# Distance tables and head biases of a decoder trunk, built during the first up projection and read back by transfer

## The chip, the cores and the metric

The kernel runs on one core of one Trainium2 chip. The metric is the time of one execution in microseconds, the median of several. The core has TensorE (PE in the profile; its weight loads are PEld), VectorE (DVE), ScalarE (ACT), GpSimd (POOL) and SyncE (SP), which issues most transfers. Each engine runs its own instructions in order and waits on semaphores.

## What is computed

A trunk of two layers on 1024 tokens of 1024 features: a short-convolution layer and a layer of dilated attention, each followed by a gated feed-forward part of 2816 features. The part that the change touches is the attention's bias:

```python
DILATED_GROUPS = ((128, 1), (512, 4), (2048, 16))
...
    delta = u + BLOCK - kk
    band = (delta >= 0) & (delta <= window // dilation)
...
    bias = -slopes[:, None, None] * (delta * dilation).astype(jnp.float32)[None]
    sc = jnp.where(valid[:, None, None], sc + bias, -jnp.inf)
...
    wts = jax.nn.softmax(jnp.stack(lses), axis=0)
```

The three branches are merged by their denominators, so one softmax over all keys gives the same: a key counts as often as branches hold it. The kernel therefore needs, for a query tile, the distance to each key, the negated logarithm of the count (a huge number where the count is zero), and per head `slope * distance + that`.

## The kernel before

All matrices are multiplied in three passes of high and low parts. VectorE makes the low part of each weight slice (its splits), ScalarE the high part. The stages follow each other: norm0, conv_in, conv_out, norm1, up0, down0, norm2, attention (attn), oproj, norm3, up1, down1, norm4.

up0 and up1 run 22 rounds (n = 0 to 21), each with seven products of sums of blocks in place of eight (p = 0 to 6), 12 matmuls a product. Eight PSUM banks are used in turn, so the second product of a round writes the bank of the first product of the round before, and TensorE waits there for u3_done, the sum third_gate<-second_up at L2837. At product p VectorE first makes the split that is needed five products later (up_low, L2381), then, in odd rounds at p = 1 one mix of hidden rows and in even rounds at p = 1 to 4 four of them (hid_mix, L2779 and L2784), at p = 5 and 6 the sums, at p = 0 of the next round the hidden rows (L2799, L2806). The mixes use two buffers in turn, and each waits until the last store of its buffer has landed. SyncE in a round loads the weights of two rounds ahead (load_set, L763, 1 MB of raw_up, released when VectorE has split the last product of the next round and GpSimd has made its sums), then stores the mixes (L782), then the hidden rows (L771, L774). GpSimd makes four weight sums a round (weight_sums, L3391).

Attention takes 8 pairs of heads in 16 steps of one query tile each, 8 per head; the last pair changes head every four steps. Per step TensorE makes scores, VectorE adds the bias and takes the maximum (negated_scores, L3062), ScalarE takes the exponential (L2194), TensorE turns the result, and so on. Between the steps stand the projections of the next pair. The first pair's projections (lines L1538) have nothing to stand between. There SyncE loads the next weights, stacks the keys (k_stack), loads again and stacks the queries (q_stack, L959), while ScalarE's queue spills the residual rows (x_spill, 4 MB, L2075) out of the way.

Before the first step VectorE builds, from GpSimd's iota (L3447), the distances, the counts of three window groups and the logarithms (L2972 to L2999), in the rows that scores and bias will use. The bias of a head is one buffer of 1024 columns, made in two halves at each change of head (head_bias, L3037; last_bias, L3049) after the last maximum of the head before, with a slope that is halved for each pair.

## Time and profile before

| | us |
|---|---|
| median of 3 runs | 2272.85 (2272.17 to 2273.74) |
| the profiled execution | 2273.41 |
| its span | 2271.6 |
| TensorE busy | 2216.3 |
| VectorE busy | 1687.8 |
| ScalarE busy | 962.3 |
| GpSimd busy | 485.1 |

A busy share is an average over all stages. In the timeline a row gives the start, the time taken, the engine, the line, the operation and in brackets how long the engine had stood before and what released it. A row with xN merges N instructions, so its time is from the first start to the last end.

### The profile page before, as it was taken

Reading aid. Unit: us, or ns where it says so; the run is one execution under the profiler, and the core shown is the slowest. Engines: PE = TensorE matmul, PEld = TensorE weight load, DVE = VectorE, ACT = ScalarE, POOL = GpSimd, SP = SyncE. Lnnn points to the kernel's source line nnn. Section 1 sums busy time; section 2 is a strip of 40 time slices with the busy share of each in tenths; the row PEclk is TensorE's granted clock in tenths of the full one; section 3 lists DMA queues with packets and bytes.
Section 4 is the critical chain, followed back from the end, with each engine's and each line's share of the span. In section 5 each row is a group of like instructions: output and inputs, shape, how many; then the busy total and the mean of one; then the engine's idle time right before and its main releaser. Section 6 shows DMA issues by size and latency. Waiting matters only on the chain. (4 is left out here: it accounts for less than half of the span.)

```text
span 2271.6 us, 31865 instructions
## 1 busy us (share of the span) xinstructions
PE 2216.3 (98%) x10604; PEld 1848.8 (81%) x10604; DVE 1687.8 (74%) x2529; ACT 962.3 (42%) x1758; POOL 485.1 (21%) x416
## 2 busy tenths in 40 slices
PE   7999998999999999999999999999899999999997
PEld 6888887888888888877888888888788888888886
DVE  6988769777777667797767666676877777776768
ACT  4322345322222243564566566565532222223453
POOL 5000026333333100251110011002533333310113
PEclk9999999999999999999999999999999999999999
DMA  5122242333333477635333233234133333338764
GB/s 158 38 56 56 96 155 61 102 108 98 111 98 112 157 265 241 204 122 161 84 85 84 67 73 83 57 107 144 50 113 107 102 104 105 103 108 281 246 227 171
DMA packets 246010, 278.24 MB, mean 122 GB/s; under 512 B 18528, under 2 KB 157792, under 8 KB 243808
## 3 DMA queue, kind: packets, MB, share of 16 engines
q1 hardware_dynamic: 242656, 264.84, 38.0%
q10 hardware_dynamic: 3200, 11.54, 1.5%
q8 instruction: 74, 1.21, 0.2%
q14 instruction: 80, 0.66, 0.1%
HBM read 202.40 MB, written 48.76 MB: 111 GB/s over the span
## 5 line engine op out<-in xcount | busy, mean ns | idle before, releaser
L1249 PE MATMUL banks<-xb_mid,up_split 128*128 128x512 f32 x2064 | 477.4, 390 | 1.5 <-DVE up_split L2381 1.5
L1249 PEld LDWEIGHTS banks<-xb_mid,up_split 128*128 128x128 f32 x2064 | 388.2, 188 | 82.5 <-DVE up_split L2381 1.9
L1338 PE MATMUL banks<-down_split 128*128 128x512 f32 x1848 | 423.0, 390 | 4.7 <-DVE down_split L2749 3.3
L1338 PEld LDWEIGHTS banks<-down_split 128*128 128x128 f32 x1848 | 345.4, 188 | 80.9 <-DVE down_split L2749 8.1
L1249 PE MATMUL banks<-xb_low,up_split 128*128 128x512 f32 x1584 | 368.8, 391 | 5.6 <-DVE xb_low L2309 2.0
L1249 PEld LDWEIGHTS banks<-xb_low,up_split 128*128 128x128 f32 x1584 | 298.1, 188 | 69.0 <-DVE up_split L2381 4.8
L2749 DVE TENSOR_TENSOR down_split<-down_raw,down_split 128x1024 fp32r<-128x1024 f32 x154 | 198.2, 1287 | 107.3 <-ACT down_split L1955 106.9
L1955 ACT CAST down_split<-down_raw 128x1024 fp32r<-128x1024 f32 x154 | 161.8, 1051 | 204.2 <-PE banks L1338 169.5
L3391 POOL TENSOR_TENSOR sums<-raw_up 128x512 f32<-128x512 f32 x88 | 117.3, 1336 | 482.3 <-DMA raw_up<-in_ffn_in_w 255.1
L1383 PE MATMUL banks<-x_hi,w_second 128*128 128x512 f32 x672 | 176.3, 394 | 0.0
L3062 DVE CUSTOM_DVE_ANT_0 scores<-banks,bias 128x896 f32<-128x896 f32 (+7 forms) x128 | 96.7, 756 | 78.8 <-PE banks L1420 63.5
L2381 DVE TENSOR_TENSOR up_split<-raw_up,up_split 128x512 fp32r<-128x512 f32 x132 | 134.0, 1019 | 18.5 <-ACT up_split L1710 18.5
L1710 ACT CAST up_split<-sums 128x512 fp32r<-128x512 f32 x176 | 108.6, 617 | 87.3 <-PE banks L1249 84.0
L2381 DVE TENSOR_TENSOR up_split<-sums,up_split 128x512 fp32r<-128x512 f32 x176 | 126.1, 719 | 18.9 <-ACT up_split L1710 18.9
L3428 POOL TENSOR_TENSOR raw_second<-raw_second,gains 128x1024 f32<-128x1024 f32 x26 | 51.5, 1983 | 401.1 <-DMA raw_second<-in_q_w 187.5
L1383 PEld LDWEIGHTS banks<-x_hi,w_second 128*128 128x128 f32 x672 | 120.5, 188 | 20.3
L1987 ACT ACTIVATE gate<-gate 128x512 f32<-128x512 f32 x44 | 27.9, 633 | 243.8 <-DVE gate L2845 243.8
L2784 DVE TENSOR_TENSOR hid_mix<-hid 128x512 f32<-128x512 f32 x88 | 69.0, 784 | 76.8 <-DMA hid_spill<-hid_mix 76.8
L3077 DVE TENSOR_TENSOR pt<-banks,pt 128x896 fp32r<-128x896 f32 (+7 forms) x128 | 96.7, 755 | 29.1 <-ACT pt L2121 28.1
L2194 ACT ACTIVATE scores<-scores,neg_max 128x896 f32<-128x896 f32 (+7 forms) x128 | 100.6, 786 | 14.1 <-DVE neg_max L3062 13.7
L1710 ACT CAST up_split<-raw_up 128x512 fp32r<-128x512 f32 x132 | 81.0, 616 | 48.9 <-PE banks L1249 44.6
L1449 PE MATMUL banks<-pt,v_split 128*128 128x256 f32 x576 | 99.6, 299 | 0.1
(227 smaller groups left out, 3607.8 us busy)
## 6 DMA issues: line engine op xcount, KB each, us to landing
raw_up<-in_ffn_in_w SPq DMA_DIRECT2D x88, 512.0 KB, 5.0
down_raw<-in_ffn_out_w SPq DMA_DIRECT2D x154, 256.0 KB, 3.4
down_raw<-hid_spill SPq DMA_DIRECT2D x154, 256.0 KB, 4.1
hid_spill<-hid_mix SPq DMA_DIRECT2D x110, 256.0 KB, 4.9
down_second<-in_ffn_out_w SPq DMA_DIRECT2D x66, 256.0 KB, 3.3
k_stack<-k_parts SPq DMA_DIRECT2D x32, 512.0 KB, 6.2
hid_spill<-hid SPq DMA_DIRECT2D x44, 256.0 KB, 2.0
raw_up<-in_conv_in_w SPq DMA_DIRECT2D x18, 512.0 KB, 5.2
```

The costliest lines, as they stand in the source:

```text
L1249: mm = pe.matmul(bank(b_out), up_part(ph, p, a)[:, q * P:(q + 1) * P], block(RIGHT_OF[p], b)[:, q, :], start=(i == 0), stop=(i == len(pass ...
L1338: mm = pe.matmul(bank(b_out), side[:, a, 0, i * P:(i + 1) * P], side[:, b, 1, :], start=(p in (M3, M5, M1, M2) and first and j == 0), stop ...
L1383: mm = pe.matmul(bank(PROJ + pos % 2), w_split(chunk0["attn"] + c)[:, w, k * P:(k + 1) * P], a[:, k, h * HALF:(h + 1) * HALF], start=(i == ...
L1449: mm = pe.matmul(psum[:, OUT, 0:2 * P].rearrange("p (n q) -> p n q", n=2), att["v_split"][pair % 2][:, j, e, :], att["pt"][:, s % 2, :, j ...
L1710: act.copy(up_part(ph, p, 0), src).then_inc(up_hi.sem, 1)
L1955: act.copy(down_part(ph, q)[:, 0], down_raw[q % len(DOWN_AT)][:]) \
L2194: act.activation(att["scores"][:, s % 2, 0:n], att["scores"][:, s % 2, 0:n], ACT.Exp, bias=neg_max[:, s % 2:s % 2 + 1], scale=-1.0, accum_ ...
L2381: dve.tensor_tensor(up_part(ph, p, 1), src, f32(up_part(ph, p, 0)), ALU.subtract).then_inc(up_lo.sem, 1)
L2749: dve.tensor_tensor(down_part(ph, q)[:, 1], down_raw[q % len(DOWN_AT)][:], f32(down_part(ph, q)[:, 0]), ALU.subtract) \
L3062: dve.tensor_tensor_reduce(out=att["scores"][:, s % 2, 0:n], in0=psum_row(SCORE + apart(s, last), n), in1=att["bias"][:, SEQ - n:SEQ], sca ...
L3077: dve.tensor_tensor(att["pt"][:, s % 2, 1, 0:n], psum_row(PROB, n), f32(att["pt"][:, s % 2, 0, 0:n]), ALU.subtract) \
L3391: pool.tensor_tensor(weight_sum(out_), a, b, op).then_inc(summed.sem, 1)
```

## The change

Seven things change.

1. The tables are built by VectorE in up0. Its rounds 3 to 13 get 22 parts: six for the tables, then one for each of the 16 heads. Odd rounds get two or three parts, at p = 2, 3 and 4, even rounds one, at p = 3, behind the mix of that product.
2. A head's part makes one table of 1024 columns with a constant slope into one of two buffers (head_table), and waits from the third head on until the last store of its buffer has landed. SyncE stores it (bias_spill) behind the round's mixes and ahead of its hidden rows.
3. The tables and buffers lie where the residual rows are. These are stored before (x_keep, eight transfers behind the loads of round 1) and loaded back in rounds 15 to 18, two tiles in each. norm2's first additions on VectorE and GpSimd wait for that.
4. GpSimd's iota moves from the start of attention to before the weight sums of round 2.
5. The bias in attention has two buffers, one per head of a pair, and is loaded: both before the third projection load in the opening, then one for each head behind the stacking of its keys, after the last maximum that reads the buffer.
6. VectorE waits for the landing in place of making the two halves.
7. The slope tile and its semaphores go.

```diff
-        slope = keep("slope", [2])
...
-               "neg_log": at(204, "neg_log", [SEQ]), "bias": at(208, "bias", [SEQ]),
-               "dist": at(212, "dist", [SEQ], F16), "v_t": at(214, "v_t", [HALF]),
+               "bias": at(204, "bias", [2, SEQ]), "v_t": at(214, "v_t", [HALF]),
                "o_second": at(216, "o_second", [P]), "o_sum": at(216.5, "o_sum", [P])}
-        dist_i = at(8, "dist_i", [SEQ], I32)
+        dist_i = at(112, "dist_i", [SEQ], I32)
+        neg_log = at(116, "neg_log", [SEQ])
+        window_bits = at(120, "window_bits", [SEQ], I32)
+        counted = at(124, "counted", [2, SEQ])
+        dist_f = at(132, "dist_f", [SEQ], F16)
+        head_table = at(136, "head_table", [2, SEQ])
...
+        x_keep = nc.dram_tensor("x_keep", (TT, P, D), F32, kind="Internal").ap()
+        bias_spill = nc.dram_tensor("bias_spill", (2 * PAIRS, P, SEQ), F32, kind="Internal").ap()
...
+        kept, x_back = sem("kept"), sem("x_back")
+        bias_out = [sem(f"bias_out{i}") for i in range(2)]
+        bias_in = [sem(f"bias_in{e}") for e in range(2)]
...
+        TABLE_SETS, TABLE_PARTS, TILES_BACK = range(3, 14), 6, {15: (0, 1), 16: (2, 3), 17: (4, 5), 18: (6, 7)}
+
+        def table_parts(n):
+
+            before = 4 * ((n - 3) // 2) + (3 if n % 2 == 0 else 0)
+            return before, {2: 0, 3: 1, 4: 2} if n % 2 and n < 13 else {2: 0, 3: 1} if n % 2 else {3: 0}
...
                 if layer == 0:
                     load_set(up, layer, 0)
                 load_set(up, layer, 1)
+                if layer == 0:
+                    for t in range(TT):
+                        sp.wait_ge(*x_new_right.at("norm1", t + 1))
+                        sp.dma_start(x_keep[t], resid[:, t, :]).then_inc(kept, 16)
...
+                        before, places = table_parts(n)
+                        for j in range(before, before + len(places)):
+                            if j >= TABLE_PARTS:
+                                head = j - TABLE_PARTS
+                                sp.wait_ge(*bias_made.at("up0", head + 1))
+                                sp.dma_start(bias_spill[head], head_table[:, head % 2, :]) \
+                                    .then_inc(bias_out[head % 2], 16)
+                    if layer == 0 and n in TILES_BACK:
+                        for b in range(2):
+                            sp.wait_ge(bias_out[b], 16 * PAIRS)
+                        sp.wait_ge(kept, 16 * TT)
+                        for t in TILES_BACK[n]:
+                            sp.dma_start(resid[:, t, :], x_keep[t]).then_inc(x_back, 16)
                     store_hidden(up, n)
...
+            def load_bias(r, e):
+
+                moving, fixed = r
+                if fixed:
+                    sp.wait_ge(*max_done.at("attn", moving * STEPS + (fixed * STEPS - (1 - e) * TT)))
+                    if not isinstance(moving, int):
+                        sp.sem_inc(held_sp, 1)
+                rows = bias_spill.rearrange("h p n -> (h p) n")
+                sp.dma_start(att["bias"][:, e, :], rows[bass.ds(moving * (2 * P) + (2 * fixed + e) * P, P), :]) \
+                    .then_inc(bias_in[e], 16)
+
...
-            for pos in range(2, 5):
+            for pos in range(2, 4):
                 load_projection(pos, 0)
+            sp.wait_ge(*xt_turned.at("norm2", TT))
+            for e in range(2):
+                load_bias((0, 0), e)
+            load_projection(4, 0)
             stack_first()
             with sp.Fori(0, PAIRS // 2 - 1) as g:
                 for pp in range(2):
                     load_projection(6 + 3 * pp, g)
                     load_projection(7 + 3 * pp, g)
                     stack_keys((g * 2, pp + 1), 0)
+                    load_bias((g * 2, pp + 1), 0)
                     load_projection(8 + 3 * pp, g)
                     stack_queries((g * 2, pp + 1), 0)
                     stack_keys((g * 2, pp + 1), 1)
+                    load_bias((g * 2, pp + 1), 1)
                     stack_queries((g * 2, pp + 1), 1)
             load_row_block("oproj", o_w[0], 0)
...
+                if ph == "norm2":
+                    dve.wait_ge(x_back, 16 * TT)
...
+            def table_part(j):
+
+                if j == 0:
+                    distances()
+                    window_counts(0)
+                elif j < 3:
+                    window_counts(j)
+                elif j == 3:
+                    masked_logs()
+                elif j < TABLE_PARTS:
+                    log_of(j - 2)
+                else:
+                    head = j - TABLE_PARTS
+                    if head >= 2:
+                        dve.wait_ge(bias_out[head % 2], 16 * (head // 2))
+                    dve.scalar_tensor_tensor(out=head_table[:, head % 2, :], in0=dist,
+                                             scalar=2.0 ** (-(head % 2 + 1) / 2 - head // 2), in1=logs,
+                                             op0=ALU.mult, op1=ALU.add).then_inc(bias_made.sem, 1)
...
+                    if layer == 0 and n in TABLE_SETS:
+                        before, places = table_parts(n)
+                        if p in places:
+                            table_part(before + places[p])
...
-            def head_bias(moving, fixed, e, part):
-
-                cols = slice((1 - part) * HALF, (2 - part) * HALF)
-                dve.wait_ge(*slope_ready.at("attn", moving + (fixed + 1)))
-                dve.scalar_tensor_tensor(out=bias[:, cols], in0=dist[:, cols], scalar=slope[:, e:e + 1],
-                                         in1=neg_log[:, cols], op0=ALU.mult, op1=ALU.add) \
-                   .then_inc(bias_ready.sem, 1)
-                dve.wait_ge(*bias_ready.at("attn", moving * 4 + (4 * fixed + 2 * e + part + 1)))
-                if e and part:
-
-                    dve.tensor_scalar(slope[:], slope[:], 0.5, None, ALU.mult) \
-                       .then_inc(slope_ready.sem, 1)
-
-            def last_bias(e, part, count):
...
-                    in1=att["bias"][:, SEQ - n:SEQ], scale=1.0, scalar=3e38,
+                    in1=att["bias"][:, place(s, last)[1], SEQ - n:SEQ], scale=1.0, scalar=3e38,
...
-                        if s + 1 in (HT, TT, TT + HT):
-                            dve.wait_ge(*max_done.at("attn", steps + (s + 1)))
-                            for part in range(1 if s + 1 == HT else 2):
-                                biases += 1
-                                last_bias(place(s + 1, last)[1], part, biases)
+                        if s + 1 == HT:
+                            dve.wait_ge(bias_in[1], 16 * PAIRS)
...
-                    other_head = s + 1 in (TT, STEPS)
-                    if other_head:
-
-                        dve.wait_ge(*max_done.at("attn", steps + (s + 1)))
-                        head_bias(moving, fixed + (s + 1) // STEPS, (s + 1) // TT % 2, 0)
+                    if s + 1 in (TT, STEPS):
+                        dve.wait_ge(bias_in[(s + 1) // TT % 2],
+                                    moving * 16 + 16 * (fixed + (s + 1) // STEPS + 1))
...
-            distances()
-            window_counts(0)
-            window_counts(1)
...
-            head_bias(0, 0, 0, 0)
-            head_bias(0, 0, 0, 1)
             project((0, 0), 5, OPENING)
+            dve.wait_ge(bias_in[0], 16)
...
+                    if ph == "up0" and n == 2:
+                        pool.wait_ge(kept, 16 * TT)
+                        pool.wait_ge(*sq2_done.at("norm1", TT))
+                        pool.wait_ge(*xn_ready.at("norm1", TT))
+                        pool.iota(dist_i[:], pattern=[[-1, SEQ]], base=SEQ - P, channel_multiplier=1) \
+                            .then_inc(dist_ready.sem, 1)
...
-            pool.wait_ge(*down_lo.at("down0", 2 * QN))
-            pool.iota(dist_i[:], pattern=[[-1, SEQ]], base=SEQ - P, channel_multiplier=1) \
-                .then_inc(dist_ready.sem, 1)
```

The order of VectorE in round 7 of up0, from the mix at p = 1 to the first two sums of p = 5. up_split is a split, raw_up the weights, sums the weight sums, head_table the new table. Before:

```order
L2784 TENSOR_TENSOR hid_mix_119<-hid 128x512
L2381 TENSOR_TENSOR up_split<-sums,up_split 128x512 x2
L2381 TENSOR_TENSOR up_split<-raw_up_90,up_split 128x512 x2
L2833 TENSOR_TENSOR second_up<-first_up,banks 128x512
L2837 TENSOR_TENSOR third_gate<-second_up,banks 128x512
L2839 TENSOR_TENSOR second_up<-second_up,banks 128x512
```

After:

```order
L2837 TENSOR_TENSOR hid_mix_119<-hid 128x512
L2434 TENSOR_TENSOR up_split<-sums,up_split 128x512
L2897 SCALAR_TENSOR_TENSOR head_table<-dist_f,neg_log 128x1024
L2434 TENSOR_TENSOR up_split<-sums,up_split 128x512
L2897 SCALAR_TENSOR_TENSOR head_table<-dist_f,neg_log 128x1024
L2434 TENSOR_TENSOR up_split<-raw_up_90,up_split 128x512
L2897 SCALAR_TENSOR_TENSOR head_table<-dist_f,neg_log 128x1024
L2434 TENSOR_TENSOR up_split<-raw_up_90,up_split 128x512
L2951 TENSOR_TENSOR second_up<-first_up,banks 128x512
L2955 TENSOR_TENSOR third_gate<-second_up,banks 128x512
```

Three heads stand between the four splits and ahead of the sums.

The order of SyncE in the same place, from the loads of the weights for two rounds ahead, through the mixes of the rounds 6 and 7, to the next loads. Before (round 7, then the start of round 8):

```order
L763 DMA raw_up_91<-in_ffn_in_w 128x8x128 x2
L782 DMA hid_spill<-hid_mix_119 128x512
L774 DMA hid_spill<-hid 128x512
L763 DMA raw_up_90<-in_ffn_in_w 128x8x128 x2
L782 DMA hid_spill<-hid_mix_118 128x512
```

After:

```order
L777 DMA raw_up_91<-in_ffn_in_w 128x8x128 x2
L796 DMA hid_spill<-hid_mix_119 128x512
L867 DMA bias_spill<-head_table 128x1024 x3
L788 DMA hid_spill<-hid 128x512
L777 DMA raw_up_90<-in_ffn_in_w 128x8x128 x2
L796 DMA hid_spill<-hid_mix_118 128x512
```

The tables' three stores stand behind the mix and ahead of the hidden rows.

The order of SyncE in the opening of attention: raw_second is the weights of a projection, k_stack and q_stack the stacked keys and queries. Before:

```order
L739 DMA raw_second<-in_q_w 128x8x128
L739 DMA raw_second<-in_kv_w 128x8x128 x2
L952 DMA k_stack<-k_parts 64x2048 x4
L739 DMA raw_second<-in_q_w 128x8x128
L959 DMA q_stack<-q_parts 64x512 x8
```

After:

```order
L753 DMA raw_second<-in_q_w 128x8x128
L753 DMA raw_second<-in_kv_w 128x8x128
L970 DMA bias<-bias_spill 128x1024 x2
L753 DMA raw_second<-in_kv_w 128x8x128
L995 DMA k_stack<-k_parts 64x2048 x4
L753 DMA raw_second<-in_q_w 128x8x128
L1002 DMA q_stack<-q_parts 64x512 x8
```

Two bias loads stand between the second and the third of the weight loads, ahead of both stacks.

## Rows read from the trace of the kernel before

**Rows 1.** The page's busy times: engine, busy us, share, instructions.

```profile
PE 2216.3 (98%) x10604; PEld 1848.8 (81%) x10604; DVE 1687.8 (74%) x2529; ACT 962.3 (42%) x1758; POOL 485.1 (21%) x416
```

**Rows 2.** Stretches: length, busy us by engine, granted clock, share and rate of transfers.

```profile
407.00:750.00 343.00, 343.00 (x1515) 284.02 (x1514) 253.35 (x334) 102.30 (x180) 104.69 (x72) 1.00 0.33 104
1060.00:1550.00 490.00, 482.31 (x2844) 419.06 (x2843) 341.20 (x877) 296.18 (x728) 37.59 (x21) 1.00 0.33 81
1022.00:1048.00 26.00, 23.64 (x103) 19.31 (x102) 23.13 (x27) 7.30 (x11) 3.38 (x2) 0.93 0.99 288
```

**Rows 3.** Timeline of rounds 8 and 9 of up0 (528 to 560 us).

```profile
529.40 8.49 SPq L782 DMA_DIRECT2D hid_spill<-hid_mix  x4
...
531.86 8.32 PE L1249 MATMUL banks<-xb_low,up_split 128*128 128x512 f32 x36
...
535.64 0.69 DVE L2784 TENSOR_TENSOR hid_mix<-hid 128x512 f32<-128x512 f32 x1 [4.47 <-DMA hid_spill<-hid_mix]
...
538.77 0.69 DVE L2837 TENSOR_TENSOR third_gate<-second_up,banks 128x512 f32<-128x512 f32 x1
...
540.02 11.04 PE L1249 MATMUL banks<-xb_mid,up_split 128*128 128x512 f32 x48
...
544.43 1.77 DVE L2806 TENSOR_TENSOR hid<-third_gate,first_up 128x512 f32<-128x512 f32 x1
...
547.93 1.01 SPq L763 DMA_DIRECT2D raw_up<-in_ffn_in_w  x2
...
548.43 0.68 DVE L2381 TENSOR_TENSOR up_split<-sums,up_split 128x512 fp32r<-128x512 f32 x1
...
548.99 1.18 SPq L782 DMA_DIRECT2D hid_spill<-hid_mix  x1
...
553.64 1.29 POOL L3391 TENSOR_TENSOR sums<-raw_up 128x512 f32<-128x512 f32 x1 [6.28 <-DMA raw_up<-in_ffn_in_w]
...
556.54 0.69 DVE L2833 TENSOR_TENSOR second_up<-first_up,banks 128x512 f32<-128x512 f32 x1 [4.04 <-PE banks L1249]
557.26 0.69 DVE L2837 TENSOR_TENSOR third_gate<-second_up,banks 128x512 f32<-128x512 f32 x1
...
559.06 1.30 PE L1249 MATMUL banks<-xb_mid,up_split 128*128 128x512 f32 x5
```

**Rows 4.** Time from issue to landing in round 9: raw_up loads, then stores.

```profile
DMA to landing us min/median/max: 4.0/4.6/5.2
...
hid_spill<-hid SPq DMA_DIRECT2D x1, 256.0 KB, 2.0
hid_spill<-hid_mix SPq DMA_DIRECT2D x1, 256.0 KB, 5.2
```

**Rows 5.** VectorE by form in the opening: count, busy, mean ns; then line 3037.

```profile
L2997 DVE TENSOR_SCALAR scores<-scores 128x1024 f32<-128x1024 f32 x2 | 1.4, 689 | 0.0
...
L2979 DVE SCALAR_TENSOR_TENSOR scores<-dist,scores 128x1024 f32<-128x1024 f16 x1 | 1.2, 1226 | 0.0
...
L3037 DVE SCALAR_TENSOR_TENSOR bias<-dist,slope,neg_log x30: 731/741/2268, 1048.5 to 1483.0; 128x512 f32<-128x512 f16 x30
```

**Rows 6.** The queue of x_spill from 1000 to 1070 us: packets, MB, share.

```profile
q10 hardware_dynamic: 1040, 4.19, 16.1%
```

**Rows 7.** Timeline of the opening of attention.

```profile
1024.58 3.42 PE L1538 MATMUL banks<-x_hi,w_second 128*128 128x512 f32 x8 [2.36 <-DVE x_lo L2253]
...
1049.32 0.44 PE L1555 MATMUL banks<-k_stack,q_stack 128*128 128x128 f32 x2 [0.42 <-DMA q_stack<-q_parts]
...
1049.91 0.60 ACT L2100 ACTIVATE q_parts<-banks 128x512 fp32r<-128x512 f32 x1 [4.01 <-DMA q_stack<-q_parts]
1050.52 1.28 ACT L2194 ACT_TABLE_LOAD   x1
...
1052.53 0.40 ACT L2194 ACTIVATE scores<-scores,neg_max 128x128 f32<-128x128 f32 x1 [0.73 <-DVE neg_max L3062]
```

**Rows 8.** Timeline of the last pair.

```profile
1505.85 0.44 PE L1115 MATMUL banks<-ident,resid 128*128 128x128 f32 x2 [0.73 <-DVE resid L3103]
```

92 lines of the change are left out of this document (40 added, 52 removed).

## Prediction

> **What bounds the kernel now.** Read the page's busy shares first: TensorE works 2216.3 of 2271.6 us [rows 1]. A saving counts only where it removes some of the 55 us in which TensorE stands, a cost only where it makes TensorE stand. Then read the windows by stage [rows 2]. From 407 to 750 us, in the first up projection, TensorE is busy for all of 343.00 us and VectorE for 253.4 (74%). In attention, 1060 to 1550 us, TensorE is busy 482.3 of 490, so 7.7 us can be won there at most, whatever VectorE is relieved of. The change takes VectorE work from a stage in which it cost TensorE little and puts it into one in which TensorE has never waited. So everything hangs on how near VectorE is to making it wait, and that is read from the timeline of two successive rounds of the up projection [rows 3].
>
> A round is 7 products of 12 matmuls; 36 matmuls pass from 531.86 to 540.02, so a product takes 2.72 us and a round 19.04. The printed rows are of rounds 8 (even) and 9 (odd). In both the late step is the sum third_gate<-second_up (L2837): it frees the bank that the second product of the next round writes. Round 8: that sum ends at 538.77 + 0.69 = 539.46, and the second product of round 9 starts at 540.02 + 2.72 = 542.74: a **margin of 3.3 us**. Round 9: 557.26 + 0.69 = 557.95 against 559.06 + 2.72 = 561.78: 3.8 us. Let E be how late VectorE comes to the sums of an even round compared with these rows, O the same for an odd one. TensorE stands once E passes 3.3 or O passes 3.8, and by the excess.
>
> How does lateness pass on? In round 9 VectorE has four splits of about 0.60 us to do after 548.43, then would be at 550.8, but starts its sums at 556.54, having waited for TensorE: **5.7 us are free in an odd round**, and O = E + added work - 5.7 if nothing else waits. In an even round there is a wait too, 4.47 us before 535.64, but it is not free time: it ends when a store of hid_mix lands, and that store is issued behind the loads of raw_up, which SyncE releases when VectorE has split the last product. If VectorE is late, the loads, the store and its landing are late by as much. So O is carried whole into the next E.
>
> **The added work in up0.** A single-input step over 128x1024 takes 0.69 us, a two-input one 1.23 [rows 5], each with 0.03 us to the next. Parts: distances and the first count 1.45; second count (two of each kind) 3.9; third 2.7; mask 1.95; each of two logs 1.95; a head 1.25. Round 3 gets 8.05 us, round 4 1.95, round 5 two logs and a head, 5.15, round 6 a head, rounds 7, 9 and 11 three heads (3.75), rounds 8, 10 and 12 one (1.25), round 13 two. In the even rounds the part stands behind the awaited mix and ahead of the sums, so it adds in full. Where a GpSimd sum runs beside a VectorE step with two SBUF inputs, that step takes 1.77 us in place of 0.68 (L2806 against the split at 548.43 [rows 3]). In the odd rounds a GpSimd sum starts at 553.64, when raw_up has landed, and now meets table work: 0 to 1.1 us, I take 0.5.
> - Round 3: O = 8.05 - 5.7 + 0.5 = 2.85. Round 4: E = 2.85 + 1.95 = 4.8, **TensorE stands 1.5 us**; E is 3.3 after it.
> - Round 5: O = 3.3 + 5.15 - 5.7 + 0.5 = 3.25. Round 6: E = 4.5, TensorE stands 1.2 us.
> - Round 7: the third head writes the buffer of the first and waits till its store has landed. That store stands in SyncE's queue behind 1 MB of raw_up and one hid_mix. The loads are issued at 547.93 and 548.4 and the second lands 5.2 us after its issue, 553.6; the 256 KB store issued at 548.99 lands 5.2 us later, 554.2, so 0.6 us behind the loads, though such a store alone takes 2.0 [rows 3, 4]. A table is 512 KB, so I put it 1.3 us behind, at 555.5. Then a head and a split: sums at 557.35, which is O = E + 0.8 = 4.1: TensorE stands 0.3. Round 8: E = 3.8 + 1.25 = 5.1, it stands 1.8 us. Rounds 9 to 12 repeat this: 3 x 2.1 = 6.3 us.
> - Round 13: O = 3.3 + 2.5 - 5.7 + 0.5 = 0.6; the lateness is gone.
>
> Sum for up0: 1.5 + 1.2 + 6.3 = **+9.0 us**. Bounds: without any overlap with GpSimd and with the store 0.9 us sooner, 1.0 + 0.7 + 3 x 1.15 = 5.2; with 1.1 us of overlap and the store 1 us later, 2.1 + 1.8 + 3 x 3.1 = 13.2. The stores of x_keep (4.19 MB, priced at the 11.3 us that x_spill's 4.19 MB took, 16.1% of a 70 us window [rows 6]) run beside the norm ahead of up0, before the second set's loads; iota moves to GpSimd there, about 1 us beside a VectorE that has splits to do. Together 0, at most +1. The 8 tiles come back 1 MB a round where the transfer share is 0.33 [rows 2]: 0.
>
> [...]
>
> **The opening of attention.** Fifteen table steps and two halves of a head bias leave VectorE, but between 1024.58 and 1049.32 TensorE waits for none of them. What it waits for is q_stack (0.42 us), then the exponentials: q_parts on ScalarE at 1049.91, a table load, exp ready at 1051.80, held by VectorE until 1052.53 [rows 7]. That 0.73 us can be saved. But the transfers are full from 1022 to 1048 (share 0.99 [rows 2]) and two bias loads, 1.05 MB, now enter SyncE's queue ahead of k_stack and q_stack. At x_spill's price they take 2.8 us; less 0.3 us of idle share, q_stack lands 2.5 us later, and exp starts 2.5 - 0.73 = **+1.8 us** later. Bounds: -0.7 (the loads find room) to +2.1.
>
> **The rest of attention.** 35 half biases (30 of them at L3037) of some 0.74 us leave VectorE [rows 5], 26 us of busy time. In the loop TensorE hardly waits. In the last pair it waits where a score came late behind a bias, as for 0.73 us at 1505.85 [rows 8]. I take **-1.2 us**, between 0 and -2.5. Each bias load waits for max_done behind a key stack that already waits for s_done; queued behind it are loads and q_stack, and q_lo_done, for which q_stack waits anyway, comes later. One table of 512 KB per 8 steps at a share of 0.33 hides.
>
> **Sum.** 9.0 + 1.8 - 1.2 = +9.6 us. The profiled execution took 2273.41 us (span 2271.6), 0.56 above the median, so 2273.4 + 9.6 - 0.6 = 2282.4.
>
> **Rivals.**
> - A, the store does not queue. If the first head's store lands before the third head is due, rounds 7 to 12 have O = 3.3 + 3.75 - 5.7 + 0.5 = 1.85 and E = 3.1, under the margin. Only 2.7 us of stalls in up0 stay: 2.7 + 1.8 - 1.2 = +3.3, 2276.1. For it: a store alone lands in 2.0 us. Against it: the 5.2 us of rows 4.
> - B, lateness is absorbed. If the 4.47 us wait of an even round is free time after all, E never passes 3.3, and up0 costs nothing: 0 + 1.8 - 1.2, about 2273.4; with the opening's best end 2270.9. Against it: the order in SyncE's queue.
> [...]
> **How the numbers follow.** Forecast 0.54, A 0.17, B 0.12, C 0.05, D 0.12. Within 0.2% of 2272.85 (2268.3 to 2277.4, what a measurement of this kernel can tell from no change) lie A and B: 0.30 with a little of the forecast's low side. Slower: 0.65. Faster: 0.05. The forecast's own bounds are 5.2 - 0.7 - 2.5 and 13.2 + 2.1 + 1, so 2274.8 to 2289.1; D adds its upper end, B and A the lower: 2272 to 2290.
>
> **What the profile after would show.** In the windows of up0 TensorE's busy time falls short of the window by about 9 us, in stands after rounds 4, 6, 8, 10 and 12, released by VectorE's third_gate sum; in odd rounds from 7 the third head's step stands behind a wait for a transfer. If these stands are there and smaller, the store's landing was mis-sized; if they are missing, the carrying-on of lateness is wrong. In the opening, q_stack's stand grows from 0.4 to about 3 us and the one before the second scores goes. If TensorE's busy sum moves instead, the clock decided.

## Result and the profile after

The changed kernel takes **2286.5 us** (median of 6 runs, 2283.41 to 2288.57) against 2273.22 us before (6 runs, 2271.22 to 2273.81): ratio **1.0057**, 95% interval 1.0046 to 1.0067. It is slower by 13.3 us. Timed a second time, beside the experiments, it took 2284.34 us against 2271.91, ratio 1.0054 (1.0040 to 1.0068). The forecast was 2282.4, the range 2272 to 2290.

The profiled execution took 2283.41 us (span 2281.6), 10.0 us more than the profiled one of before; it was the fastest of its six. The busy times of its page, which answer to [rows 1], say little:

```profile
PE 2218.6 (97%) x10604; PEld 1847.7 (81%) x10604; DVE 1678.5 (74%) x2501; ACT 962.2 (42%) x1758; POOL 486.7 (21%) x416
```

VectorE is relieved by 9 us in sum, TensorE is busy 2.3 us more and stands 7.7 us more. The windows by stage, which answer to [rows 2] and are set to the same work (length, busy us of PE, PEld, DVE, ACT, POOL, granted clock, share and rate of transfers), say where:

```profile
407.00:758.00 351.00, 345.04 (x1515) 283.44 (x1514) 286.28 (x365) 102.38 (x180) 105.00 (x72) 1.00 0.41 137
1031.00:1057.00 26.00, 23.66 (x101) 19.40 (x102) 8.07 (x9) 7.29 (x10) 1.90 (x1) 0.93 1.04 304
1069.00:1560.00 491.00, 480.92 (x2837) 417.62 (x2836) 315.37 (x837) 295.59 (x728) 37.71 (x21) 1.00 0.37 95
```

In the first up projection TensorE, busy for all of 343 us before, now stands for 6 of 351. In the opening VectorE falls from 23.1 to 8.1 us and TensorE's time does not move. In attention VectorE has 26 us less to do and TensorE stands more than before, 10.1 us in place of 7.7.

The list of waits in the first up projection (engine, who waits for whom, us in total, times, longest) names the two that are new:

```profile
DVE head_table L2897 <- DMA bias_spill<-head_table: 9.1, 3, 3.1
PE banks L1300 <- DVE third_gate L2955: 5.8, 5, 1.4
```

The timeline of rounds 8 and 9, which answers to [rows 3], shows both at work:

```profile
541.52 1.22 DVE L2837 TENSOR_TENSOR hid_mix<-hid 128x512 f32<-128x512 f32 x1 [4.15 <-DMA hid_spill<-hid_mix]
542.67 1.21 DVE L2897 SCALAR_TENSOR_TENSOR head_table<-dist_f,neg_log 128x1024 f32<-128x1024 f16 x1
...
546.32 0.69 DVE L2955 TENSOR_TENSOR third_gate<-second_up,banks 128x512 f32<-128x512 f32 x1
...
547.15 5.23 PE L1300 MATMUL banks<-xb_mid,up_split 128*128 128x512 f32 x22 [1.20 <-DVE third_gate L2955]
...
557.82 6.99 SPq L867 DMA_DIRECT2D bias_spill<-head_table  x3
...
563.23 1.23 DVE L2897 SCALAR_TENSOR_TENSOR head_table<-dist_f,neg_log 128x1024 f32<-128x1024 f16 x1 [3.09 <-DMA bias_spill<-head_table]
...
565.69 0.69 DVE L2955 TENSOR_TENSOR third_gate<-second_up,banks 128x512 f32<-128x512 f32 x1
```

Round 8: the awaited mix, then the head (1.2 us), and third_gate ends at 547.01 where TensorE was ready at 545.95: it stands 1.20 us. Round 9: the third head waits 3.09 us for the store of the first, issued at 557.82 behind 1 MB of raw_up. The transfers of that stretch, issue to landing (KB each, median us), answer to [rows 4]:

```profile
raw_up<-in_ffn_in_w SPq DMA_DIRECT2D x4, 512.0 KB, 4.7
bias_spill<-head_table SPq DMA_DIRECT2D x4, 512.0 KB, 3.9
hid_spill<-hid_mix SPq DMA_DIRECT2D x5, 256.0 KB, 4.6
```

**A table by stage.** A trace can be laid on another by counting matmuls: both kernels have 10604 of them in the same order, so the n-th of one is the n-th of the other, and the difference of their start times is how late the kernel is there. The table gives by how much this lateness grows in each stage, in us against the profiled execution of before; one line for each kernel of this study (the experiments follow).

| kernel | up0 | down0, norm2 | opening | loop | last pair, oproj | norm3 | up1, down1 |
|---|---|---|---|---|---|---|---|
| changed | +7.95 | +0.87 | -0.11 | +1.83 | +0.69 | -1.45 | +0.25 |
| changed, again | +9.27 | +0.96 | -0.07 | +1.76 | +0.08 | -1.47 | +0.18 |
| up0_alone | +9.80 | -0.11 | +1.61 | +0.67 | -0.41 | -1.50 | -0.17 |
| odd_rounds | +2.13 | +0.84 | +0.02 | +1.45 | +0.78 | -1.47 | +0.33 |
| four_tables | +3.03 | +0.85 | +0.51 | +1.57 | +2.23 | -1.51 | -0.22 |
| shifted_code | +8.99 | +0.85 | +0.02 | -0.21 | +0.68 | -0.19 | -0.01 |
| before_shifted | 0.00 | -0.02 | +0.16 | +1.91 | -0.46 | -1.44 | +0.64 |
| bias_twice | +9.50 | +0.89 | +2.48 | +1.83 | +2.37 | -0.41 | -0.18 |
| iota_last | +9.25 | -0.06 | +1.74 | +2.15 | -0.37 | -0.80 | +0.66 |
| mended | 0.00 | -0.08 | +1.37 | -0.51 | -0.22 | -1.42 | -0.15 |
| mended_later | 0.00 | +0.01 | -0.05 | -0.57 | -0.47 | -1.57 | -0.12 |

The column norm3 is not the change's: the kernel before with nothing but 12 idle instructions has the same -1.44. The profiled execution of before had a stretch of 3.4 us at half clock (granted 0.50, which is meant wherever half clock is named) at the very end of that norm, at 1641.8 us; the kernels with -1.4 to -1.6 have none at that place. The stage ahead of up0 is left out of the table: there the traces differ by up to 1.1 us either way, and mostly with the time at which the granted clock first rose to 1.00 (15.4 to 26.1 us).

Three things in it were not in the prediction. **Norm2, +0.9:** VectorE and GpSimd at the end of the norm, first before, then after:

```profile
1018.34 0.99 POOL L3447 IOTA dist_i<- 128x1024 int32 x1
1018.75 1.13 DVE L2368 TENSOR_SCALAR acc_tile<-resid,rstd 128x1024 f32<-128x1024 f32 x1
```

```profile
1026.19 4.20 POOL L3469 TENSOR_TENSOR raw_second<-raw_second,gains 128x1024 f32<-128x1024 f32 x2
1026.59 2.05 DVE L2421 TENSOR_SCALAR acc_tile<-resid,rstd 128x1024 f32<-128x1024 f32 x1
...
1029.91 1.06 PE L1109 MATMUL banks<-ident,acc_tile 128*128 128x128 f32 x8 [1.16 <-DVE x_lo L2304]
```

With the iota gone from there, GpSimd starts its scaling 1 us sooner, beside the last normalisation, which then takes 2.05 us in place of 1.13, and TensorE stands 1.16 (iota_last below, with the iota back, has -0.06 in that column). **The loop, +1.8:** VectorE stands twice at the start of the 2nd and of the 3rd pass, with nothing to wait for that the profile shows ("issue"); here the 2nd pass:

```profile
1192.80 0.69 DVE L3111 CUSTOM_DVE_ANT_0 scores<-banks,bias 128x512 f32<-128x512 f32 x1 [2.37 <-issue]
...
1196.67 0.16 DVE L3135 RECIPROCAL rden<-den 128x1 f32<-128x1 f32 x1 [2.31 <-issue]
```

Before, the first of these was there (2.19 us at 1184.53) and the second was not. **The last pair, +1.1 of its sum:** the bias load is queued ahead of the second o_w load, which GpSimd and VectorE need first (in the second trace of the same kernel TensorE's stand at this place is 1.17 us in place of 1.76, so the sum there is +0.08):

```profile
1466.97 2.02 SPq L970 DMA_DIRECT2D bias<-bias_spill  x1
...
1469.03 2.39 SPq L753 DMA_DIRECT2D raw_second<-in_o_w  x1
...
1476.47 1.90 POOL L3469 TENSOR_TENSOR raw_second<-raw_second,gains 128x1024 f32<-128x1024 f32 x1 [33.09 <-DMA raw_second<-in_o_w]
...
1479.48 1.23 DVE L2293 TENSOR_TENSOR w_second<-raw_second,w_second 128x1024 fp32r<-128x1024 f32 x1 [4.08 <-ACT w_second L1662]
```

### The profile page after: what moved, and what is told of

It reads as the page before. It is cut to its first block and busy times, and to the rows that moved or that the text cites. A ratio compares the mean times of both kernels' runs of the same rounds, so it can differ in the third digit from the quotient of the medians.

```text
span 2281.6 us, 31892 instructions
## 1 busy us (share of the span) xinstructions
PE 2218.6 (97%) x10604; PEld 1847.7 (81%) x10604; DVE 1678.5 (74%) x2501; ACT 962.2 (42%) x1758; POOL 486.7 (21%) x416
## 5 line engine op out<-in xcount | busy, mean ns | idle before, releaser
L2188 ACT ACTIVATE resid<-banks,rden 128x64 f32 (+1 forms) x128 | 40.2, 314 | 142.1 <-PE banks L1514 141.9
```

## Experiments

### Why up0 costs 8 to 10 us

**No work in even rounds (odd_rounds).**

```diff
-TABLE_SETS, TABLE_PARTS, TILES_BACK = range(3, 14), 6, {15: (0, 1), 16: (2, 3), 17: (4, 5), 18: (6, 7)}
+PARTS_OF = {3: 2, 5: 2, 7: 3, 9: 3, 11: 3, 13: 3, 15: 3, 17: 3}
+TABLE_SETS, TABLE_PARTS, TILES_BACK = tuple(PARTS_OF), 6, {18: (0, 1), 19: (2, 3, 4), 20: (5, 6, 7)}
 def table_parts(n):
-    before = 4 * ((n - 3) // 2) + (3 if n % 2 == 0 else 0)
-    return before, {2: 0, 3: 1, 4: 2} if n % 2 and n < 13 else {2: 0, 3: 1} if n % 2 else {3: 0}
+    return sum(c for m, c in PARTS_OF.items() if m < n), {2 + i: i for i in range(PARTS_OF[n])}
```

> The changed kernel with the table and head steps in odd rounds of the first up projection alone: two parts in rounds 3 and 5, three in 7, 9, 11, 13, 15 and 17, none in an even round; the 8 tiles come back in rounds 18 to 20. Everything from the second half of the down projection on is as in the changed kernel. My theory (3.3 us of margin in even rounds, 5.7 us free in odd ones, lateness carried through the even round): round 3 has 5.35 us of work, round 5 4.65, under 5.7; from round 9 each pair adds at most 0.8 to 1.2 us of lateness through the third head's wait for its store, which stays under the margin until round 15 or 17. TensorE's stands of 1.44, 0.93, 1.20, 1.16 and 1.09 us after rounds 4 to 12 go; up0 is 0 to +0.7 us against the kernel before instead of +7.9, so the whole is 7 to 8 us shorter than the changed kernel, 2275.5 to 2276.5. Rival 1 (every table step slows TensorE a little wherever it stands, since it shares SBUF or the transfers): up0 keeps 5 us or more of its +7.9. Rival 2 (lateness is absorbed in even rounds): up0 at 0 and VectorE's sums in even rounds no later than in the kernel before, where my theory has them later from pair to pair.

Measured: 2277.6 us (11 runs), ratio 1.0021 (1.0012 to 1.0030), 7 to 9 us under the changed kernel. The stands after rounds 4 to 12 are gone, so rival 1 falls. But up0 keeps 2.13 us where 0.7 at most were expected. The margin says why. It is the time from the end of the sum third_gate<-second_up to the start of the second product of the next round, which waits for it, read for each round from the timeline:

| round | 7 | 8 | 9 | 10 | 11 | 12 | 13 | 14 | 15 | 17 | 19 |
|---|---|---|---|---|---|---|---|---|---|---|---|
| before | 3.8 | 3.3 | 3.8 | 3.7 | 3.8 | 3.8 | 3.8 | 1.6 | 3.8 | 3.8 | 3.8 |
| changed | 0.1 | 0.1 | 0.1 | 0.1 | 0.1 | 0.1 | 3.8 | 2.0 | 3.8 | 3.8 | 3.8 |
| four_tables | 3.1 | 1.1 | 3.8 | 2.5 | 3.8 | 2.3 | 3.8 | 1.8 | 3.8 | 3.8 | 3.8 |
| odd_rounds | 3.3 | 2.6 | 1.9 | 1.7 | 1.4 | 1.1 | 0.7 | 0.3 | 0.1 | 0.1 | 3.8 |
| mended | 3.4 | 2.6 | 3.8 | 3.4 | 3.8 | 3.6 | 3.8 | 2.1 | 3.8 | 3.8 | 3.8 |

(0.1 is a margin used up: TensorE starts 0.15 us behind the end of the sum when it has stood for it, so it stands or is about to.) In odd_rounds each odd round has three heads and a wait for a store, a little more than its free time. Rounds 10, 12 and 14 have no added work at all and the margin does not come back in them: 1.9, 1.7, 1.4, 1.1, 0.7, 0.3. **Lateness is carried through the even round**, as the prediction said and rival 2 denied. From round 15 the margin is spent, and 0.27, 0.25 and 0.41 us are lost after rounds 15, 16 and 17. The largest loss, 1.19 us, comes after round 18, where the wait for the store is 5.58 us long:

```profile
731.17 0.69 DVE L2837 TENSOR_TENSOR hid_mix<-hid 128x512 f32<-128x512 f32 x1 [5.58 <-DMA hid_spill<-hid_mix]
...
735.13 3.23 PE L1300 MATMUL banks<-xb_mid,up_split 128*128 128x512 f32 x13 [0.91 <-DVE third_gate L2955]
```

The awaited store is the first of these; the tiles come behind it:

```profile
724.28 9.14 SPq L796 DMA_DIRECT2D hid_spill<-hid_mix  x4
733.53 0.86 SPq L874 DMA_DIRECT2D resid<-x_keep  x2
```

It took 6.9 us from issue to landing. The tiles' loads, the first that this kernel issues, start 2.4 us after the wait was over, so they have no part in it. Why the store took longer than the 5 to 5.5 us of most stays open; the kernel before, without any tiles, has four of 6.0 to 6.8 us between 407 and 750 us.

**No wait for the store (four_tables).**

```diff
+def head_slot(head):
+    return (head_table if head % 4 < 2 else counted)[:, head % 2, :]
...
-if head >= 2:
-    dve.wait_ge(bias_out[head % 2], 16 * (head // 2))
-dve.scalar_tensor_tensor(out=head_table[:, head % 2, :], in0=dist,
+if head >= 4:
+    dve.wait_ge(bias_out[head % 4], 16 * (head // 4))
+dve.scalar_tensor_tensor(out=head_slot(head), in0=dist,
```

> The changed kernel with four buffers for head tables in place of two (the space of the counts is free by then), so that the third head of an odd round overwrites a table whose store was issued a round or two before. Steps and places are unchanged. My theory: the 3.1 us wait of the third head in rounds 7, 9 and 11 goes, an odd round has 3.75 us of added work against 5.7 us free, lateness falls from 3.3 to 1.4 or 1.8 us, and the head of the next even round (1.25 us) no longer passes the margin. The stands after rounds 8, 10 and 12 and those of 0.32 us after 9 and 11 go, 5.1 us in all; those after 4 and 6 stay: up0 +2.8 us, the whole 5.1 us below the changed kernel, 2278 to 2279 in a profile. Rival (each head step that stands in an even round costs TensorE its own 1.25 us, whatever came before): only the 0.32 us stands go, up0 +7, the whole 0.6 to 1 us shorter.

Measured: 2279.45 us (8 runs), ratio 1.0028 (1.0017 to 1.0039). The heads of round 9 now follow each other with a split between them:

```profile
553.22 1.21 DVE L2902 SCALAR_TENSOR_TENSOR counted<-dist_f,neg_log 128x1024 f32<-128x1024 f16 x1
554.96 1.21 DVE L2902 SCALAR_TENSOR_TENSOR counted<-dist_f,neg_log 128x1024 f32<-128x1024 f16 x1
556.69 1.21 DVE L2902 SCALAR_TENSOR_TENSOR head_table<-dist_f,neg_log 128x1024 f32<-128x1024 f16 x1
...
559.24 0.69 DVE L2960 TENSOR_TENSOR third_gate<-second_up,banks 128x512 f32<-128x512 f32 x1
```

TensorE stands after rounds 4 and 6 only (1.47 and 1.01 us), and up0 is +3.03 (expected +2.8). The +2.23 of its last pair is for the most part clock: a stretch of 3.4 us at half clock follows the stand ahead of o_w there. The head of the even round is still there in rounds 8, 10 and 12 and costs nothing: the margin falls to 1.1, 2.5 and 2.3 and is not used up. So an even round's head cost its full time only because the wait of the odd round had spent the margin; the rival, a local cost, falls.

**Up0 by itself (up0_alone).**

The kernel before, with these lines of the changed one in the up projection (and the buffers that they need); attention is as before, with its own tables and no load_bias:

```diff
+sp.dma_start(x_keep[t], resid[:, t, :]).then_inc(kept, 16)
...
+sp.dma_start(bias_spill[head], head_table[:, head % 2, :]).then_inc(bias_out[head % 2], 16)
...
+sp.dma_start(resid[:, t, :], x_keep[t]).then_inc(x_back, 16)
...
+if p in places:
+    table_part(before + places[p])
```

> The kernel before with the first up projection of the changed one: x_keep is stored and brought back, the tables and the 16 heads are built and stored in rounds 3 to 13 exactly as in the changed kernel, but nobody reads them; attention builds its own tables and biases as before. So the stored tables are work whose result is not used. [...]
Measured: 2282.03 us (5 runs), ratio 1.0039 (1.0026 to 1.0053): 8.8 us. Up0 is +9.80 in its trace, not +7.9, since round 8 stands longer (2.54 us against 1.20): VectorE's wait for the store of hid_mix ends 0.8 us later than in the changed kernel's trace (542.29 against 541.52), though this execution had entered up0 0.9 us sooner. The same was seen when the changed kernel was timed again. The second stand was, as expected, not there in the loop; the +0.67 of that column lies elsewhere and was not followed up.

**The changed kernel again (after_again).**

> The changed kernel itself, timed again beside the others. Its one profiled execution was the fastest of six (2283.4 against a median of 2286.5), so the trace accounts for 10.0 us of a median of 13.3. Theory 1: the stands of the first up projection vary with the landing of the store of hid_mix on which each even round waits (4.15 us of wait in round 8 here, 5.45 in the kernel with up0 alone, where TensorE then stood 2.54 us and ran 11 matmuls at half clock): in this profile the stands after rounds 4 to 12 add up to more than 5.8 us where the time is more than 2284, and the time falls by what the kernels without these stands save. The median is 2285 to 2287. Theory 2: the 3 us were the chip of that day; here the median is 2283 to 2284, the ratio 1.0045.

Measured: 2284.34 us (5 runs, 2283.56 to 2286.12), ratio 1.0054 (1.0040 to 1.0068). Its trace has +9.27 in up0 against +7.95 in the first. The row of the stand after round 8, and the window behind it, with TensorE's granted clock in the third place from the end:

```profile
548.50 4.72 PE L1300 MATMUL banks<-xb_mid,up_split 128*128 128x512 f32 x13 [2.25 <-DVE third_gate L2955]
```

```profile
548.50:551.50 3.00, 3.00 (x10) 2.41 (x11) 2.97 (x6) 1.14 (x2) 0.54 (x1) 0.72 0.25 100
```

The stand is 2.25 us in place of 1.20, and 1.3 us behind its end a stretch of 3.4 us at half clock begins. So rival D of the prediction is in part true: four of the six traces with these places of the table work (up0_alone, after_again, bias_twice, iota_last) have this stand at 2.05 to 2.54 us and the half clock behind it, two (the first one of the changed kernel and shifted_code, 1.20 and 1.37) have neither. Part of the loss comes back: behind the slow stretch the margin of round 9 is 1.5 us in these four traces, and the stands after rounds 9 and 10 (0.3 and 1.4 us of lateness) are gone or down to 0.2. Over the six, up0 costs 7.95 to 9.80 us, 9.1 in the mean. That gives 1.2 of the 3.1 us by which the first median lies above its profile; the rest, and why the store of hid_mix sometimes lands a microsecond later, stay open. The median of 2284.34 lies between what the two theories expected (2285 to 2287, and 2283 to 2284), so it decides for neither: it is 2.2 us below the first one, and that of before 1.3 below its first.

### What the loop's second stand is

**Code moved by 24 instructions (shifted_code) and by 12 (before_shifted).**

In the changed kernel, at the head of VectorE's program:

```diff
+for _ in range(24):
+    dve.sem_inc(held, 1)
 dve.wait_ge(pre_in, 16 * pres["norm0"])
```

In the kernel before, in round 1 of up0:

```diff
+if layer == 0 and k == PRODUCTS + 3:
+    for _ in range(12):
+        dve.sem_inc(held, 1)
```

> The changed kernel with 24 semaphore increments that nobody waits for ahead of VectorE's first work, so that the whole of its program lies 24 instructions further on; no step is moved or added elsewhere. In the changed kernel the loop over pairs starts 1588 instructions into VectorE's program and stands a second time at its 13th instruction, the reciprocal, at the start of the 2nd and 3rd pass; in the kernel before the loop starts at 1576 and there is one stand only. [...]
> The kernel before with 12 semaphore increments that nobody waits for in VectorE's program, in round 1 of the first up projection where VectorE has time. They move the start of the loop over pairs from the 1576th to the 1588th instruction of VectorE's program, where the changed kernel has it. If the second fetch stand depends on where the code lies, it appears here too: VectorE stands some 2.2 us ahead of the first reciprocal of the 2nd and 3rd pass, TensorE 0.6 to 0.7 us each time, and from there on the kernel is 0.8 us later per pass, 1.6 in all, in the trace; the median rises by 1 to 2 us. If the second stand belongs to the bias transfers of the changed kernel, nothing appears and the time is that of the kernel before.

The start of the 2nd pass in shifted_code: the stand before the reciprocal is gone, the one before the first scores stays.

```profile
1194.32 0.69 DVE L3113 CUSTOM_DVE_ANT_0 scores<-banks,bias 128x512 f32<-128x512 f32 x1 [2.12 <-issue]
...
1195.80 0.15 DVE L3137 RECIPROCAL rden<-den 128x1 f32<-128x1 f32 x1
```

The same place in before_shifted, the kernel before with nothing added but 12 instructions that do nothing: the stand appears.

```profile
1184.98 0.69 DVE L3065 CUSTOM_DVE_ANT_0 scores<-banks,bias 128x512 f32<-128x512 f32 x1 [2.07 <-issue]
...
1188.85 0.16 DVE L3089 RECIPROCAL rden<-den 128x1 f32<-128x1 f32 x1 [2.32 <-issue]
```

Loop: -0.21 against +1.83 in the one, +1.91 against 0 in the other. Medians 2283.47 us (5 runs, ratio 1.0043, 1.0030 to 1.0057) and 2273.53 us (11 runs, ratio 1.0007, 0.9998 to 1.0016). The whole times alone would not show it: the first is 0.9 us under the changed kernel's second median where 2.4 were expected, since in its trace up0 and norm3 are 1.0 and 1.3 us longer, and the second is not clear of no change. (The 24 instructions delay the first matmul by 1.2 us, but 12 matmuls on nothing of that is left.) The traces show it: the second stand has nothing to do with biases, it is **where VectorE's code lies**, and 2.0 us of the changed kernel's loss are an accident of its instruction count. What VectorE does in these stands is not shown: the profile has them as "issue", 2.37 and 2.31 us in the changed kernel's 2nd pass. That they are fetches, with a boundary between blocks at about the 1600th instruction, was the author's guess in the expectations, and no run shows it. The changed kernel's trace has packets in the queue that the profile names q14 instruction (8192 bytes each) at 1192.59 us, within the first stand, and at 1194.72, within the second; but such packets also start at 1184.24 and 1186.42 in the kernel before and at 1194.07 and 1195.87 in shifted_code, and neither has the second stand.

### What the opening's transfers cost

**Two more loads (bias_twice).**

```diff
 for e in range(2):
+    sp.dma_start(att["scores"][:, e, :], bias_spill[2 + e]).then_inc(bias_in[0], 16)
     load_bias((0, 0), e)
```

> The changed kernel with two more loads of 512 KB of stored head tables in the opening of attention, one ahead of each bias load, into the scores buffer that is free then; the first scores wait for them too. They are not used. In the changed kernel the first two bias loads did not delay q_stack: transfers ran at 403 GB/s from 1036 to 1042 us where they had run at 281 in the like stretch of the kernel before, and ended as k_stack was issued. If transfers queue, as my prediction had it, and only the room was misjudged, another 1.05 MB finds none: at 400 GB/s k_stack and q_stack land up to 2.6 us later and TensorE waits 1.5 to 2.9 us for q_stack in place of 0.34. If the loads run beside the others without delaying them, that wait stays under 0.6 us.

**The iota put back (iota_last).**

```diff
+pool.wait_ge(*down_lo.at("down0", 2 * QN))
+pool.iota(unused_i[:], pattern=[[-1, SEQ]], base=SEQ - P, channel_multiplier=1) \
+    .then_inc(dist_ready.sem, 1)
 for c in (2, 3, 4):
     scale_chunk(c)
```

and, for the last pair,

```diff
-load_bias((0, PAIRS - 1), 0)
 load_row_block("oproj", o_w[0], 1)
+load_bias((0, PAIRS - 1), 0)
```

> The changed kernel with two of the mended kernel's edits alone: an iota, its result unused, at its old place on GpSimd behind the down projection, and the last pair's bias load behind the second o_w load. The first projection and its stands stay as in the changed kernel. The stand of 1.16 us before the last transposes of the norm goes, since VectorE's last normalisation no longer starts with GpSimd's scaling beside it. Theory 1: in the changed kernel that stand covered part of the delay of q_stack behind the bias loads; without it TensorE comes sooner and waits longer for q_stack (1.2 us or more in place of 0.34 to 0.57), so at the first scores nothing or at most 0.5 us is won. Theory 2: the stand was a cost by itself, and 0.9 us are won there. In the last pair the stand of 1.17 to 1.97 us around 1480 us falls to 0.9 or less (0.67 in the kernel before), 0.5 to 1.0 us. Whole: 0.5 to 1.5 us by theory 1 and 1.4 to 1.9 by theory 2 below the changed kernel, less than its runs scatter, so the trace decides.

Measured: one execution of bias_twice (2288.99 us), and 2283.7 us for iota_last (4 runs, ratio 1.0050, 1.0035 to 1.0065). The four rows are the use of q_stack in bias_twice, iota_last, and in the two kernels that follow, mended and mended_later:

```profile
1061.56 0.44 PE L1607 MATMUL banks<-k_stack,q_stack 128*128 128x128 f32 x2 [1.97 <-DMA q_stack<-q_parts]
```

```profile
1059.64 0.44 PE L1607 MATMUL banks<-k_stack,q_stack 128*128 128x128 f32 x2 [2.30 <-DMA q_stack<-q_parts]
```

```profile
1050.51 0.69 PE L1612 MATMUL banks<-k_stack,q_stack 128*128 128x128 f32 x2 [3.60 <-DMA q_stack<-q_parts]
```

```profile
1051.02 0.44 PE L1612 MATMUL banks<-k_stack,q_stack 128*128 128x128 f32 x2 [0.69 <-DMA q_stack<-q_parts]
```

From the issue of x_spill to the use of q_stack it is 28.81 us before, 29.98 in the changed kernel, 32.56 in bias_twice, 30.89 in iota_last, 30.71 in mended and 29.42 in mended_later. 1.05 MB more in bias_twice: 2.58 us later, 407 GB/s. This distance also grows where TensorE has a second stretch of half clock ahead of it: up0_alone, with no bias load, has 30.71, and bias_twice has such a stretch too. But its q_stack loads were issued at the same distance as in the changed kernel (22.00 us, against 22.06), and the first one landed at 31.99 against 29.39, 2.6 us later.

The transfers do queue, and in iota_last, where TensorE no longer loses 1.16 us at the norm's end, it waits 2.30 us for q_stack in place of 0.34. So **the delay of q_stack that the prediction forecast exists, and in the changed kernel the new stand ahead of it covers most of it**: norm2 and opening together are +0.8 in the changed kernel, +1.7 in iota_last. Putting the iota back cured the stand and made the stage 0.9 us longer instead of shorter: theory 1, and more of it than it allowed, since q_stack comes 0.9 us later behind x_spill than in the changed kernel. Why it does is not settled: the first of its loads lands at the same distance (29.46 against 29.39), the second, for which TensorE also waits, 0.9 later; the bias loads are issued 0.9 us sooner behind x_spill there (1.74 us against 2.68).

The clock has a part in this stage too: up0_alone, with no bias load, is +1.61, all of it ahead of q_stack, with 6.8 us at half clock where before had 3.4. The last pair falls from +0.69 (+0.08 in the second trace) to -0.37, as expected. The two whole times, 2283.7 and 2284.34, are nearer than the medians scatter, so this rests on traces.

### All causes taken away

**mended** has work in odd rounds only (two parts in rounds 3 and 5, three in 7, four in 9, 11 and 13, three in 15), four tables, tiles back at 1 MB a round, both edits of iota_last, and 24 idle instructions in round 1 of up0. **mended_later** is mended with

```diff
-for e in range(2):
-    load_bias((0, 0), e)
+load_bias((0, 0), 0)
 load_projection(4, 0)
 stack_first()
+load_bias((0, 0), 1)
```

> The changed kernel with all that the trace and the four kernels before this one point to: no table or head step in an even round and up to four heads in an odd one (5.0 us against 5.7 free), four buffers for head tables so that no head waits for a store, the tiles back at 1 MB a round in rounds 16 to 19, an iota at its old place behind the down projection (its result unused), the last pair's bias load behind the second o_w load, and 24 unused semaphore increments in round 1 so that the loop's start does not lie just ahead of a block boundary. Theory: up0 +0 to +0.5 us, end of the down projection 0, opening -0.7, loop 0, last pair -0.4 to 0: the kernel before or up to 1 us less, 2272 to 2273.5, ratio 0.9990 to 1.0005. Rival: building tables beside the up projection costs something that none of these stands shows (transfers, SBUF), and 2 us or more of loss stay.

> The mended kernel with one load moved: the bias of the second head of the first pair is issued behind q_stack in place of ahead of k_stack, since it is needed only eight steps later. In the mended kernel q_stack is used 30.7 us after x_spill is issued (28.8 in the kernel before) and TensorE waits 3.60 us for it; 1.05 MB more in the opening made it 2.6 us later still. If the queue is what delays q_stack, taking 0.5 MB out of it brings q_stack 1.3 us sooner: TensorE's wait is 2.0 to 2.6 us, the distance 29.3 to 29.7 us, and the whole about 1.3 us below the mended kernel, median 2271.5 to 2272.5, the kernel before or just under it. If the wait comes of something else (the 5.8 to 6.7 us in which k_stack is issued, the load of q_w), it stays at 3 us or more.

Measured: mended 2273.07 us (11 runs) against 2271.91, ratio 1.0005 (0.9996 to 1.0014); mended_later **2271.17 us** (11 runs) against 2272.52, ratio **0.9996** (0.9987 to 1.0005). The medians are 1.9 us apart, 1.3 were expected, but their ratios' intervals overlap, and neither kernel differs from the one before by more than its interval. In both up0 is 0.00: the same tables and 16 heads, the same stores, and TensorE never waits in it. The opening of mended came out at +1.37 and not at the -0.7 expected of it: that -0.7 was read from the changed kernel, where the late norm hid the queue. TensorE came 1.3 us sooner to q_stack, since this time its granted clock stayed at 1.00 behind the norm, and gave all of it back there. In mended_later the opening is at -0.05. The distance to q_stack is 1.3 us shorter, as expected; the wait is 0.69 us and not the 2.0 to 2.6 expected, since TensorE had its stretch of half clock behind the norm again and came later. The loss of 12 to 13 us lay in the places of a schedule, none of it in the work itself; and with all of it taken away the change is worth nothing that can be measured.

## Why the prediction was right, and where not

The result of 2286.5 lies in the range and on the side that had 0.65; the forecast of 2282.4 was 4 us low. The mechanism of the largest term, up0, was forecast and is shown. That the whole came out so near is in part luck: three costs that nobody had foreseen, 4.0 us in all, met forecast costs that were smaller, as the sum below shows.

- **Up0, +9.0 forecast.** Measured +7.95 in the profiled execution, 9.1 in the mean of six. The stands are where they were forecast, after rounds 4, 6, 8, 10 and 12, and TensorE is released by third_gate in all of them. Their sizes, as the lateness by matmul number grows there, against the forecast: 1.70 (1.5), 1.22 (1.2), 1.45 (1.8), 1.41 (1.8), 1.33 (1.8), then 0.17 after round 7 and 0.33 after 9 and 11 (0.3). The even rounds from 8 on were sized 0.4 too high: the prediction gave all of them the margin of round 8, 3.3 us, and the table of margins has 3.7 and 3.8 before for rounds 10 and 12. Round 8 was the low one because its awaited store took 6.2 us from issue to landing; in the changed kernel it took 5.1.
- **The store that queues.** It landed 5.4 us after its issue at 557.82, so at 563.2, 2.0 us behind the second raw_up load (issued at 555.91, landed 5.3 us later), where the prediction had 1.3. Counted from the issue of the first raw_up load it is 7.7 us (555.48 to 563.2), against 7.6 forecast (547.93 to 555.5). The next such store, issued at 564.48 with no load ahead of it, took 2.6 us. Had the awaited one taken 2.6, it would have landed at 560.4, and the head, ready at 560.14, would have waited 0.3 us; the trace has 3.09 us of wait. So what rival A assumed, that the store lands before the third head is due, did not happen. Its forecast of 2.7 us for up0 without the wait was right: four_tables has 3.03.
- **Lateness carried through the even round.** Right; rival B is answered by the margins of odd_rounds.
- **x_keep, iota, tiles: 0.** Right for the stores and for tiles at 1 MB a round. Wrong for the iota: the prediction asked what it costs where it goes (nothing), and not what moves up where it leaves. GpSimd's scaling did, beside VectorE's last normalisation: +0.9.
- **The opening, +1.8 (-0.7 to +2.1).** Measured -0.1 there, with the +0.9 ahead of it. The mechanism was right, the size of the first two loads was not: they made x_spill land 2.5 us later behind its issue (15.3 against 12.8), as reckoned, but q_stack is used only 1.2 us later (29.98 against 28.81), and that was hidden behind a stand that the prediction did not have. The price of 2.5 us held for the next two (2.6 in bias_twice). Of the 0.73 us that the exponentials were to come sooner, half came: TensorE's stand for neg_max falls from 1.37 to 0.73 us, and one of 0.37 for ScalarE is new:

```profile
1060.90 0.51 PE L1471 MATMUL banks<-k_stack,q_stack 128*128 128x256 f32 x2 [0.73 <-DVE neg_max L3111]
1061.78 0.33 PE L1486 MATMUL banks<-ident,scores 128*128 128x128 f32 x1 [0.37 <-ACT scores L2245]
```

  The room also was misjudged: a share of 0.99 [rows 2] was read as full. In mended_later 0.5 MB went in, q_stack was used 0.6 us later than before (29.42), and the stage lost nothing. The share does not tell how much is moved. First before, in the stretch behind x_spill, then a like stretch after, when x_spill was still under way and k_stack not yet (before, k_stack starts at 1033.08, within the stretch):

```profile
1030.00:1036.00 6.00, 6.00 (x30) 4.97 (x29) 4.34 (x5) 2.13 (x3) 1.11 (x1) 1.00 1.04 281
```

```profile
1036.00:1042.00 6.00, 6.00 (x25) 4.90 (x24) 0.66 (x1) 1.29 (x2) 0.00 (x0) 0.89 1.03 403
```

- **The rest of attention, -1.2.** Less than half of it is shown. Loop and last pair are -1.04 in mended_later, but up0_alone and before_shifted, whose attention makes its own biases, have -0.41 and -0.46 in the last pair too, at another place, so a difference of this size need not be the change's. What is: the stand of [rows 8], 0.73 us, falls to 0.39 in all traces of the changed kernel and its mended forms. In the changed kernel the gain is overlaid by two costs that the prediction had not: the loop's second stand (+2.0) and the load ahead of o_w (+1.1). The second could have been read: the prediction listed what is queued behind each bias load in the loop and left the last pair out.
- **Sum.** The unforeseen terms, 0.9 + 2.0 + 1.1 = 4.0, are as much as the forecast was low, but in the profiled execution others went against them: opening -1.9, norm3 -1.45, up0 -1.05. 9.6 + 4.0 - 4.4 is 9.2 of the 10.0 us measured there; the gain in attention that came out 0.6 smaller than forecast, and the last column's 0.25, make the rest.
- **Rival D** (clock lost at the new stands) was priced at 1.8 us for each of four stands. The traces give the clock as a share of full speed, 0.50 for 3.4 us at a time (rival C reckoned with 3.6); none shows a figure in GHz, so the 1.2 that rival C names rests on no run. The loss came in at one stand of up0, in four of six traces, and cost less than that: up0 is 9.5 us in the mean of these four against 8.5 in the other two, the longer stand included.

## What to carry to other kernels

Work that is moved beside a full engine is free only while the margin of each round holds (mended keeps 2.1 us or more in the rounds of the table and has 0.00 in up0), and a round whose wait ends with its own store does not win lateness back (odd_rounds: 1.9, 1.7, 1.4, 1.1 us of margin in rounds 9 to 12): follow the lateness through two successive rounds, and put the added work where time is free, with as many buffers as stores can be under way. Of what is moved away ask also what moves up in its place (+0.9 us here), and of every load that is added, in each place where it is added, what stands behind it in its queue (+1.1 us in the last pair). Before an effect in a loop is put down to a change, move the code by a few idle instructions: that alone was worth 2 us in the traces here.
